# Sigmoid reciprocals of a recurrence by exp(-ln) on ScalarE and a Newton step on VectorE

### What does this kernel compute?

```python
w_log = -jax.nn.softplus(-(w0 + jnp.tanh(xw @ w1) @ w2)) - 0.5     # log sigmoid, less a half
decay = jnp.exp(-jnp.exp(w_log))                                   # exp(-exp(-0.5) * sigmoid)
a = jax.nn.sigmoid(a0 + (xa @ a1) @ a2)
kk = k * k_k
kk = kk / jnp.maximum(jnp.sqrt(jnp.sum(kk * kk, -1, keepdims=True)), 1e-12)
k = k * (1.0 + (a - 1.0) * k_a)
y, S = wkv7_scan(r, decay, k, v, -kk, kk * a, S0)                  # state recurrence per head
```

### What was edited?

The reciprocal x = 1/d is made from a guess g = exp(-ln d), computed by ScalarE, and one Newton step x = g(2 - d g), computed by VectorE in two operations. The logarithms join those of slot 4, the exponentials move to slot 5 with those of the two roots. The guesses stand in `c_mid` and `c_sum`, which are free at that time. The Newton step of `gate_a` is in slot 7 and that of `sig_w` in slot 8. The sums 1+exp are capped at 1e30. The group norm's multiply moves from slot 5 to slot 6. For the first tile the key norm's maximum is taken ahead of the preparing slots.

```diff
@@ -116,7 +116,7 @@
 
     F32, F32R = mybir.dt.float32, mybir.dt.float32r
     ALU, ACT, AX = mybir.AluOpType, mybir.ActivationFunctionType, mybir.AxisListType
-    MUL, ADD, SUB, MAX = ALU.mult, ALU.add, ALU.subtract, ALU.max
+    MUL, ADD, SUB, MAX, MIN = ALU.mult, ALU.add, ALU.subtract, ALU.max, ALU.min
     GAMMA = float(np.exp(-0.5))
 
 
@@ -1152,9 +1152,9 @@
         mixes_used(dve)
         dve_keys(dve, 0)
         dve_one_plus(dve, 0, chain)
+        dve_norms(dve, 0)
         for k in range(7):
             dve_prepare(dve, 0, k, chain)
-        dve_norms(dve, 0)
         make_lo(dve, C_V + 3)
         for k in range(7, SLOTS):
             dve_prepare(dve, 0, k, chain)
@@ -1529,7 +1529,9 @@
             if tile_of(i - 2) and k == 2:
                 act_square(act, i - 2)
             if k == 4:
-                act_roots(act, i + 1, i - 2, chain)
+                act_logs(act, i + 1, i - 2, chain)
+            elif k == 5:
+                act_exps(act, i + 1, i - 2, chain)
             if tile_of(i) and k == 11:
                 act_bonus(act, i)
             if tile_of(i - 1):
@@ -1602,7 +1604,7 @@
             bank = filled(act, key)
             read(act.activation(halves(dst_t[:, :]), pair_of(bank), ACT.Exp, scale=-1.0, bias=neg_w0a0[:, n, f:f + 1]), key)
 
-    def act_roots(act, f, done, chain):
+    def act_logs(act, f, done, chain):
 
         if done is not None and tile_of(done):
             act.wait_ge(S("var_made"), done + 1)
@@ -1611,11 +1613,27 @@
 
             emptied(act, ("ss", f))
             chain.mark(act.activation(tmp_q[:, :], tmp_q[:, :], ACT.Ln, scale=float(2 ** 24)))
+            act.wait_ge(S("plus_made"), f + 1)
+            if f:
+                act.wait_ge(S("a_made"), f)
+                act.wait_ge(S("r_made"), 2 * f)
+            chain.mark(act.activation(c_mid[:, :], gate_a[:, :], ACT.Ln))
+            chain.mark(act.activation(c_sum[:, :], sig_w[:, :], ACT.Ln))
+
+    def act_exps(act, f, done, chain):
+
         chain.wait()
         if done is not None and tile_of(done):
             act.activation(stats[:, 1, :], stats[:, 1, :], ACT.Exp, scale=-0.5).then_inc(S("std_made"), 1)
         if tile_of(f):
             act.activation(tmp_q[:, :], tmp_q[:, :], ACT.Exp, scale=-0.5, bias=tab("log_shift")).then_inc(S("kk_root"), 1)
+            act.activation(c_mid[:, :], c_mid[:, :], ACT.Exp, scale=-1.0)
+            act.activation(c_sum[:, :], c_sum[:, :], ACT.Exp, scale=-1.0).then_inc(S("guessed"), 1)
+
+    def act_roots(act, f, done, chain):
+
+        act_logs(act, f, done, chain)
+        act_exps(act, f, done, chain)
 
     def act_seeds(act, f):
 
@@ -1774,7 +1792,7 @@
                     dve_centre(dve, i - 2, chain)
                 elif k == 3:
                     dve_variance(dve, i - 2)
-                elif k == 5:
+                elif k == 6:
                     dve_normed(dve, i - 2)
                 elif k == 15:
                     dve_bonus(dve, i - 2)
@@ -1860,8 +1878,8 @@
     def dve_one_plus(dve, f, chain):
         emptied(dve, ("zw", f))
         emptied(dve, ("za", f))
-        dve.tensor_scalar(sig_w[:, :], sig_w[:, :], 1.0, None, ADD)
-        chain(dve.tensor_scalar(gate_a[:, :], gate_a[:, :], 1.0, None, ADD))
+        dve.tensor_scalar(sig_w[:, :], sig_w[:, :], 1.0, 1e30, ADD, MIN)
+        dve.tensor_scalar(gate_a[:, :], gate_a[:, :], 1.0, 1e30, ADD, MIN).then_inc(S("plus_made"), 1)
 
     def gram_masks(name):
 
@@ -1881,12 +1899,9 @@
 
     def dve_prepare(dve, f, k, chain):
 
-        part = T // 4
-        if 6 <= k <= 9:
-            x = sig_w[:, (k - 6) * part:(k - 5) * part]
-            ins = dve.reciprocal(x, x)
-            if k == 9:
-                chain.mark(ins)
+        if k == 8:
+            chain(dve.scalar_tensor_tensor(sig_w[:, :], sig_w[:, :], -1.0, c_sum[:, :], MUL, MUL))
+            chain.mark(dve.scalar_tensor_tensor(sig_w[:, :], sig_w[:, :], 2.0, c_sum[:, :], ADD, MUL))
         elif k == 10:
 
             chain.wait()
@@ -1905,11 +1920,10 @@
             dve.tensor_copy(d[:, NPT - 1:NPT], c_mid[:, TP - 1:TP])
             chain(dve.tensor_copy(d[:, NPT:], c_mid[:, TP + TS - 1:T:TS]))
             dve.tensor_tensor(c_sum[:, :], c_mid[:, :], sig_w[:, :], SUB).then_inc(S("sums_made"), 1)
-        elif 2 <= k <= 5:
-            x = gate_a[:, (k - 2) * part:(k - 1) * part]
-            ins = dve.reciprocal(x, x)
-            if k == 5:
-                ins.then_inc(S("gate_a_made"), 1)
+        elif k == 7:
+            dve.wait_ge(S("guessed"), f + 1)
+            chain(dve.scalar_tensor_tensor(gate_a[:, :], gate_a[:, :], -1.0, c_mid[:, :], MUL, MUL))
+            dve.scalar_tensor_tensor(gate_a[:, :], gate_a[:, :], 2.0, c_mid[:, :], ADD, MUL).then_inc(S("gate_a_made"), 1)
         elif k == 13:
 
             dve.wait_ge(S("kk_a_made"), f + 1)
```

### Where does the old version spend its time?

The page is one execution under the profiler, slowest core; times in us unless marked ns, Lnnn a source line. Parts: engine busy times, 40 slices in busy tenths (PEclk is TensorE's granted clock), DMA queues, the critical chain, the costliest instruction groups (busy, mean ns, idle before and its releaser), DMA issues.

```text
span 2123.8 us, 37593 instructions
## 1 busy us (share of the span) xinstructions
PE 1952.6 (92%) x15616; PEld 1839.2 (87%) x15616; DVE 1305.0 (61%) x2108; ACT 745.4 (35%) x1298; POOL 183.4 (9%) x183
## 2 busy tenths in 40 slices
PE   2989988888889898999999989989999899999996
PEld 2979867777777898999999989986579899999996
DVE  7683567888874469763267545165655976326754
ACT  3443244455545243221122233235763322112222
POOL 3000222223330000000000000002310000000000
PEclk9999989999999999999999999999999999999998
DMA  2212000000001221212221122326522121222111
GB/s 110 101 47 81 9 2 15 15 15 15 14 13 50 99 80 60 80 65 75 82 78 65 62 93 79 138 76 228 193 93 78 60 80 65 75 80 80 63 64 62
DMA packets 30327, 150.72 MB, mean 71 GB/s; under 512 B 4784, under 2 KB 7600, under 8 KB 17872
## 3 DMA queue, kind: packets, MB, share of 16 engines
q1 hardware_dynamic: 30160, 148.32, 20.1%
HBM read 137.84 MB, written 10.47 MB: 70 GB/s over the span
## 4 chain that ended last, share of the span: by engine, by line
PE 79%; DVE 13%; ACT 4%; issue 3%; DMA 0%; DVEq 0%; POOL 0%; ACTq 0%; SPq 0%; POOLq 0%
PE ps L621 18%; PE ps L622 18%; PE ps L623 18%; PE ps L1402 3%; PE ps L702 2%; PE ps L704 2%; PE ps L703 2%; DVE mix_f L1172 2%; DVE gram L1878 1%; PE ps L2083 1%; DVE x_lo L756 1%; DVE w_lo L616 1%; PE ps L1387 1%; PE ps L2103 1%; PE ps L1283 1%
## 5 line engine op out<-in xcount | busy, mean ns | idle before, releaser
L621 PE MATMUL ps<-x_hi,w_hi 128*128 128x320 f32 x2208 | 693.1, 314 | 66.8 <-DVE x_lo L756 34.4
L623 PE MATMUL ps<-x_hi,w_lo 128*128 128x320 f32 x2208 | 688.7, 312 | 0.0
L622 PE MATMUL ps<-x_lo,w_hi 128*128 128x320 f32 x2080 | 649.2, 312 | 0.0
L621 PEld LDWEIGHTS ps<-x_hi,w_hi 128*128 128x128 f32 x2208 | 420.8, 191 | 71.8 <-issue 44.9
L616 DVE TENSOR_TENSOR w_lo<-raw,w_hi 128x2048 fp32r<-128x2048 f32 (+2 forms) x110 | 229.8, 2090 | 411.9 <-ACT w_hi L610 411.8
L623 PEld LDWEIGHTS ps<-x_hi,w_lo 128*128 128x128 f32 x2208 | 420.6, 190 | 0.0
L622 PEld LDWEIGHTS ps<-x_lo,w_hi 128*128 128x128 f32 x2080 | 396.5, 191 | 0.2
L610 ACT ACTIVATE w_hi<-raw 128x2048 fp32r<-128x2048 f32 (+2 forms) x110 | 192.0, 1746 | 413.2 <-PE ps L623 413.2
L621 PE MATMUL ps<-hid_hi,w_hi 128*128 128x320 f32 x704 | 217.7, 309 | 0.0
L622 PE MATMUL ps<-hid_lo,w_hi 128*128 128x320 f32 x704 | 217.7, 309 | 0.0
L623 PE MATMUL ps<-hid_hi,w_lo 128*128 128x320 f32 x704 | 217.7, 309 | 0.0
(11 more groups left out here) (270 smaller groups left out, 2918.9 us busy)
## 6 DMA issues: line engine op xcount, KB each, us to landing
raw<-in_w_gate SPq DMA_DIRECT2D x22, 1024.0 KB, 4.8
raw<-in_w_up SPq DMA_DIRECT2D x22, 1024.0 KB, 4.8
raw<-in_w_down SPq DMA_DIRECT2D x16, 768.0 KB, 4.4
raw<-in_w_down SPq DMA_DIRECT2D x16, 640.0 KB, 3.8
raw<-in_w_kv SPq DMA_DIRECT2D x8, 1024.0 KB, 4.7
past_k<-in_past_k SPq DMA_DIRECT2D x8, 1024.0 KB, 6.3
past_v<-in_past_v SPq DMA_DIRECT2D x8, 1024.0 KB, 4.8
raw<-in_w_r SPq DMA_DIRECT2D x4, 1024.0 KB, 7.4
```

What stands on the lines that cost most here:

```text
L621: pe.matmul(out, w, x, start=start, stop=False)
L622: pe.matmul(out, w, xl, start=False, stop=False)
L623: return pe.matmul(out, wl, x, start=False, stop=stop)
```

### How long did it take before?

| what | value |
|---|---|
| time, median of 3 runs | 2131.71 us (2125.27 to 2136.62) |
| the profiled execution | 2125.83 us, span 2123.8 us |
| mean granted TensorE clock | 0.972 |
| busy over the span: PE, DVE, ACT, POOL | 1952.6, 1305.0, 745.4, 183.4 us |
| recurrence, 445 to 495 us: PE, DVE, ACT, POOL busy | 44.27, 42.69, 25.95, 14.12 of 50 us |
| one round in the steady part | about 51.5 us |

### What did the forecast say?

The prediction took a chain alternating between TensorE, VectorE and ScalarE to bound each tile, with in-order VectorE delaying its links. Net +0.6 us per tile over seven tiles, about +4 us, took 2131.7 to 2136 us, range 2116 to 2147.

### What happened to the run time?

Slower: a run takes 2.2% more time than it did.

The changed kernel takes 2175.96 us (median of 4 runs, 2175.24 to 2181.73), the kernel before 2132.53 us: ratio 1.0215, 95% interval 1.0189 to 1.0241. It is 43 us slower, where 2136 us and a range of 2116 to 2147 had been forecast. The profiled execution has a span of 2173.5 us at a mean granted TensorE clock of 0.954 (before: 2123.8 us at 0.972).

What follows compares the result with a forecast made beforehand.

Steps and rivals of the forecast that it cites:

- Sizes of the works: Per tile: VectorE loses 9.1 us of reciprocals, gains 4 to 5 us of Newton operations; ScalarE gains 2.9 us.
- The nearest row: Profile row of a VectorE operation with two streamed operands, 1.39 us, used to size the Newton operations.
- the row of 0.88 us: Profile time of other VectorE operations of this length, used beside 1.39 us to size each Newton operation at 1.0 to 1.3.
- That the place decides and not the sum: Reciprocals removed in slots 2 to 6 give the chain 0.5 to 1 us; late exponentials take about as much back.
- the rival with 2100 us: Chain follows VectorE's total load: 4.5 us less per tile over seven tiles, 31 us; faster by over 0.5%: chance 0.2.
- The mask in slot 9 would be 1 to 1.5 us later: In slots 7 and 8 four Newton operations replace two reciprocals, about 2 us more, delaying the mask 1 to 1.5 us.
- GpSimd's key work would start some 4 us later and its slack hide most of it: GpSimd's key work in each tile starts some 4 us later; its slack hides most of that.
- A net of +0.6 us per tile: All gains and delays in the recurrence together: +0.6 us per tile, about +4 us over seven tiles.
- The 0.4 us that the reciprocal gone from slot 9 was to give back: Slot 9 loses a reciprocal on VectorE, which returns about 0.4 us against the later mask.
- TensorE's clock: No term in the prediction: it sums delays and work in microseconds and does not mention the clock.

Runs made afterwards that it cites:

- VectorE's side alone: Kernel before with its reciprocals out and two Newton-shaped operations each in slots 7 and 8, a constant as guess; ScalarE's queue unchanged: 2183.48 us, ratio 1.0260.
- ScalarE's four passes alone: Changed kernel without its Newton steps, ScalarE's second exponential writing straight into gate_a and sig_w: 2140.35 us, ratio 1.0044 to the kernel before.

### Why was the prediction wrong?

The prediction said no measurable change (2136 us): VectorE would be relieved, but two of its operations would hold back one mask, +0.6 us per tile. The kernel became 43 us slower.

**The main cause** is the place of the Newton operations, in pairs in slots 7 and 8. It holds back VectorE's mask of slot 9, TensorE waits 1.9 us for it in slot 10, and TensorE's granted clock falls to half behind that wait. Of the 48.4 us by which six rounds are longer, 37.3 are the same 3154 products taking longer and 11 are more idle time of TensorE. Operations of the same shape alone, put into slots 7 and 8 of the old kernel in the place of its reciprocals, gave 2183 us. Spread over slots 3, 5, 7 and 9 they gave 2124 us, against 2127 to 2132 for the kernel before.

- **Sizes of the works: right.** Four Newton operations of 1.0 to 1.3 us were put down, 4 to 5 us in all; they take 4.3 us together, 0.81 us each where nothing lengthens them. The nearest row was put at 1.39 us and the row of 0.88 us with the others; but that one too reads two streamed tensors, and it was the nearer. ScalarE's four passes take 0.72 us each, with no further table load. Without the Newton steps the kernel took 2140 us, about 9 us over the kernel before, and a round at the full clock was 0.4 us longer.
- **That the place decides and not the sum: right, and the rival with 2100 us fell.** With the operations spread, VectorE worked 16 us less in six rounds and the kernel gained 3 us.
- **The mask in slot 9 would be 1 to 1.5 us later: nearly right in size, by luck.** It starts 3.2 us after its product has ended, 1.6 before: 1.6 us later. The prediction had two operations of 1.0 to 1.3 us in the place of one reciprocal of 1.14. Two of 0.81 us would have made only 0.5 us. The other 1.2 us are VectorE operations that grew longer beside GpSimd's key work: the second `sig_w` operation takes 1.30 us in that round, 1.58 in the mean, and the `spread` operation ahead of the pair 1.65 instead of 0.97. GpSimd's TENSOR_SCALAR takes 1.85 us there, 0.87 before. The Trainium skill, SBUF — State Buffer, section "SBUF: two separate sides", has a VectorE operation with two SBUF inputs and a GpSimd operation that reads SBUF shut each other out, on a shared port pair, for the length of whichever holds it. The trace agrees as far as it shows: where the two overlap in this round, one keeps its length and the other grows.
- **GpSimd's key work would start some 4 us later and its slack hide most of it: the start nearly right, the hiding wrong.** It starts about 5.5 us later in a round without an earlier fall of the clock. It waits for the late `gate_a`, and so it runs beside the operations ahead of the mask.
- **A net of +0.6 us per tile: too small, about 2 to 2.5.** Two rounds at the full clock with the same extra products take 58.3 us (changed) and 56.3 us (before). The prediction's own terms, 1 to 1.5 us less 0.4, give 0.6 to 1.1, and it took the lowest; 1.1 us would have made 2139 us. The 0.4 us that the reciprocal gone from slot 9 was to give back did not come, since the adds behind it waited for TensorE.
- **TensorE's clock: left out, and this is the step that failed.** The prediction added waits in microseconds and took each product at its old duration. In the trace the clock is 0.5 from 8 to 18 us and from 28 to 39 us of a late round, and a group of 20 products takes 2.40 us instead of 1.33. That is the lower of its two levels, 1.2 GHz for 2.4. A late round of the changed kernel takes 61.5 us; with the clock held up by five extra products in slots 3 and 10 it takes 55.6 us, 1.5 us of which are the three of slot 10. So about 7 of the 10 us of that round are the clock, 2 to 2.5 the wait itself. The Trainium skill, TensorE: Matmul & The Clock Gate, section "Part 1: The HAM clock gate", says that "the default state is throttled, and activity releases the throttle"; by that rule, the trace agrees: the fall of slot 10 comes behind the 1.9 us wait, and added work on TensorE mostly keeps it away.

**What stays open.**

- What about the place does it: the pair ahead of the mask, or the late `gate_a` that moves GpSimd's work beside it. The spread operations changed both, and no run changed one alone.
- What tips the clock. A wait of 1.3 us in slot 3, for ScalarE's copy of the key tokens, is in the rounds of both kernels. Five rounds of the old kernel kept the full clock through it and one late round did not. With the spread operations all kept it. With VectorE's side alone five of six rounds lost it in slot 4, with ScalarE's four passes alone four of six. Two extra products that shortened this wait to 0.24 us took the fall of slot 4 away in the changed kernel, so the wait has a part in it, but it does not settle it. Nor does the wait of slot 10: with those extra products it was still 1.8 us long, and the clock mostly stayed up.
- Whether extra products could fill the gap of slot 10 itself. They landed behind the wait.
- Whether the full change would win with its Newton step spread. ScalarE's guess is ready only in slot 6 there, so `gate_a` could not go to slots 3 and 5.

### What carries over to other kernels?

When a change moves work within an in-order queue, look for the slot in which the chain's next operation stands behind the longest run of moved work, and count every engine that the move also shifts: its operations can grow longer beside those of another. If the matrix engine waits there, read its granted clock in the rows of that stretch: a wait that is added once can be paid several times over by products that run at half clock behind it. Try the moved operations at other places, away from the chain's next link, before asking whether the sum of work has fallen.

### What did the hardware show that was not expected?

- The waits in the changed kernel's rounds from 329 us on were 2.3 us at most, and the clock was down for 7 to 11 us each time, once 17 (read in steps of 1 us), several times the wait; the six rounds had a mean clock of 0.86 after and 0.97 before.
- At half clock the waits of the other engines grow too, so that the profile puts little blame on VectorE: its busy time in six rounds fell from 247 to 232 us while the rounds grew by 48 us.
- Extra products with no use made six rounds of the changed kernel 19 us shorter when there were few (335.3 against 354.3 us), and the whole kernel probably some 12 us faster beside its kernel before. When there were many the kernel took as long as without them (2174.3 against 2176.0 us), and in the kernel before they cost 24 us.
- VectorE operations with two inputs of 128x640 took 0.81 us alone and 1.30 to 2.16 us where they overlapped GpSimd's; the sum of VectorE's work had been no guide to that.
